# One schedule for attention and the LayerNorm stage: smaller K/V buffers, no barrier, LayerNorm scratch in the output buffer

**Profiler page.** One profiled execution on the slowest core, in us unless ns is written; L12 is line 12 of the kernel. 1 busy time (PEld: TensorE's weight loads), 2 busy tenths in 40 slices (PEclk: granted clock), 3 DMA queues, 4 the chain that ended last, 5 costly groups with the idle time before them and its releaser, 6 DMA issues.

```text
span 941.4 us, 15862 instructions; the slowest of 8 cores (926.7 to 941.4 us)
## 1 busy us (share of the span) xinstructions
PE 727.6 (77%) x4788; PEld 351.6 (37%) x4788; DVE 555.5 (59%) x960; ACT 509.4 (54%) x1100; POOL 363.1 (39%) x308
## 2 busy tenths in 40 slices
PE   0599989999797889887556756897897896677771
PEld 0244444555343444443212223444444453322220
DVE  1048566667679999899700124555855674376673
ACT  1255536555446666676522235755756577466553
POOL 3287756657234768677530000001101100033332
PEclk9799989999899888998657878798998965699997
DMA  9903030335420200200189455242202655234341
GB/s 170 158 12 45 1 46 1 46 45 70 67 42 4 45 2 1 46 1 1 25 150 183 120 113 153 81 102 46 46 12 37 97 122 176 68 139 152 135 157 68
DMA packets 43380, 70.32 MB, mean 75 GB/s; under 512 B 1952, under 2 KB 33696, under 8 KB 43040
## 3 DMA queue, kind: packets, MB, share of 16 engines
q0 software_dynamic: 32496, 32.52, 24.1%
q1 hardware_dynamic: 10800, 36.79, 11.7%
HBM read 93.43 MB, written 8.39 MB: 108 GB/s over the span
## 4 chain that ended last, share of the span: by engine, by line
PE 52%; DVE 15%; DMA 14%; issue 10%; ACT 6%; POOL 2%; DVEq 0%; ACTq 0%; POOLq 0%; SPq 0%
PE pb L312 23%; DMA xt<-xT 8%; PE pb L694 6%; DMA bias<-brow 5%; PE pb L861 4%; PE pb L314 4%; PE pb L775 3%; DVE st L589 3%; PE pb L494 3%; DVE s L593 3%; PE pb L489 2%; PE pb L798 1%; PE pb L581 1%; DVE stat L875 1%; DVE r L867 1%
## 5 line engine op out<-in xcount | busy, mean ns | idle before, releaser
L312 PE MATMUL pb<-w,xt 128*128 128x512 bf16 x1056 | 284.7, 418 | 72.0 <-DMA bias<-brow 36.3
L312 PEld LDWEIGHTS pb<-w,xt 128*128 128x128 bf16 x1056 | 103.8, 105 | 207.5 <-issue 124.8
L694 PE MATMUL pb<-xt,w 128*128 128x512 bf16 x320 | 87.6, 430 | 34.8 <-DMA xt<-xT 20.6
L789 DVE TENSOR_TENSOR p<-px,ebi 128x640 bf16<-128x640 f32 x96 | 79.8, 864 | 28.6 <-ACT px L785 21.4
L781 ACT ACTIVATE px<-pb 128x512 f32<-128x512 f32 x128 | 77.0, 602 | 34.2 <-PE pb L775 29.2
L861 PE MATMUL pb<-w,ot 128*128 128x512 bf16 x256 | 66.7, 408 | 28.7 <-ACT ot L853 23.8
L811 POOL TENSOR_TENSOR oa<-oa,sga 128x512 bf16<-128x512 f32 x16 | 19.8, 1237 | 162.6 <-DVE oa L806 122.6
L305 POOL DMA_DIRECT2D xt<-xT x20 | 18.7, 935 | 141.6 <-PE pb L775 51.6
L711 DVE CAST va<-pb 128x512 bf16<-128x512 f32 x20 | 13.8, 691 | 92.3 <-PE pb L314 92.3
L775 PE MATMUL pb<-qtg,kt 64*128 64x128 bf16 x688 | 52.9, 236 | 18.6 <-ACT px L785 16.8
L891 POOL TENSOR_TENSOR out<-rn,lnp_alias 128x1024 f32<-128x1024 f32 x16 | 37.6, 2348 | 74.7 <-DVE rn L889 74.7
(11 more groups left out here) (152 smaller groups left out, 1433.6 us busy)
## 6 DMA issues: line engine op xcount, KB each, us to landing
xt<-xT POOLq DMA_DIRECT2D x20, 1024.0 KB, 10.8
stg<-tabb SPq DMA_DIRECT2D x32, 448.0 KB, 3.9
w<-w_in POOLq DMA_DIRECT2D x9, 1024.0 KB, 22.7
xn_alias<-xN SPq DMA_DIRECT2D x16, 512.0 KB, 3.6
out<-out SPq DMA_DIRECT2D x16, 512.0 KB, 2.7
stg<-tabi SPq DMA_DIRECT2D x8, 320.0 KB, 7.8
w<-w_out POOLq DMA_DIRECT2D x2, 1024.0 KB, 9.5
lbl_alias<-lbl SPq DMA_DIRECT2D x1, 1024.0 KB, 6.5
```

Of the source, the lines that this page charges most:

```text
L312: ins = e.matmul(BB[bank][:, :], lhsT=XT[buf][:, k, tl * 128:(tl + 1) * 128], rhs=W[:, k, wslot * 512:(wslot + 1) * 512], start=(k == 0), ...
L694: ins = e.matmul(BB[bank][:, :], lhsT=W[:, k, wc0:wc0 + 128], rhs=XT[buf][:, k, :], start=(k == 0), stop=(k == 7))
L789: P.op("dve", lambda e, pb=pb, nj=nj, c0=c0, tabv=tabv, PX32=PX32: e.tensor_tensor(out=P16[pb][:, 0:nj * 128], in0=PX32[:, 0:nj * 128], in ...
```

**Old kernel.**

- measured time, median of 2 runs: 945.72 us (942.17 to 949.27)
- profiled execution, its own time: 942.95 us
- span of the profile (slowest core): 941.4 us
- busy over the span: PE, DVE, ACT, POOL: 77%, 59%, 54%, 39%
- busy from 810 to 820 us: PE, DVE, ACT, POOL: 8.07, 2.67, 2.33, 0.00 us
- busy from 860 to 870 us: PE, DVE, ACT, POOL: 6.72, 6.39, 7.22, 3.41 us
- busy from 930 to 942 us: PE, DVE, ACT, POOL: 0.00, 1.54, 1.64, 2.34 us

**Task.**

```python
h = jnp.einsum('btd,de->bte', x, w_in) + b_in
q_a, k_a, v_a, g_a, q_h, z_fwd, z_bwd, i_h, g_h = jnp.split(h, split_at, axis=-1)
o_a = neighbourhood_attention(heads_a(q_a), heads_a(k_a), heads_a(v_a), rpb)  # 8 x 16 window
o_a = o_a * jax.nn.silu(g_a)
...
o_h = o_fwd + o_bwd          # two HGRN2 scans, one per direction
...
y = jnp.einsum('bte,ed->btd', jnp.concatenate([o_a, o_h], axis=-1), w_out) + b_out
r = (DEEPNORM_ALPHA * x + y).astype(jnp.float32)
mu = jnp.mean(r, axis=-1, keepdims=True)
var = jnp.mean(jnp.square(r - mu), axis=-1, keepdims=True)
r = (r - mu) * lax.rsqrt(var + LN_EPS) * ln_gain + ln_bias
```

**Change tried.** The K and V buffers hold the 20 tiles that attention reads instead of all 24. The barrier before the last stage goes, with the reuse of attention's memory, so the scheduler orders attention and the last stage as one segment. The scratch of the LayerNorm is the output buffer itself, and the multiplication by the gain goes from VectorE to GpSimd.

```diff
-    KT = A("kt", [128, 4, NTOK], BF16)
-    VA = A("va", [128, NT * 8, 65], BF16)
+    KT = A("kt", [128, 4, 20 * 128], BF16)
+    VA = A("va", [128, 20 * 8, 65], BF16)
...
-            proj_t(7, 1, m4 * 128, KT[:, m4, g * 512:(g + 1) * 512], 4 + m4, f"KT{g}")
+            c0, c1 = (256 if g == 0 else 0), (256 if g == 5 else 512)
+            proj_t(7, 1, m4 * 128, KT[:, m4, g * 512 + c0 - 256:g * 512 + c1 - 256], 4 + m4, f"KT{g}", c0, c1)
...
-                                       lhsT=KT[p0:p0 + 64, m4, (T + j) * 128:(T + j + 1) * 128],
+                                       lhsT=KT[p0:p0 + 64, m4, (T + j - 2) * 128:(T + j - 1) * 128],
...
-    P.barrier()
-    A.reset(phase_mark)
 
     R32s = [A(f"r32{i}", [128, 1024], F32) for i in range(2)]
-    RN32s = [A(f"rn32{i}", [128, 1024], F32) for i in range(2)]
     OUT32 = [A(f"out{i}", [128, 1024], F32) for i in range(2)]
+    RN32s = OUT32
...
         P.op("act", lambda e: e.activation(out=RN32[:, :], in_=R32[:, :], func=AF.Identity, accum_out=STAT[:, 0:1]),
-             r=["R320_" + sx, "R321_" + sx], w=["RN32_" + sx, "STAT0_" + sx])
+             r=["R320_" + sx, "R321_" + sx], w=[f"OUT{xb}", "STAT0_" + sx])
...
-        P.op("dve", lambda e: e.tensor_tensor(out=RN32[:, :], in0=RN32[:, :], in1=LNP[:, 0:1024], op=ALU.mult),
-             r=["RN32_" + sx, "LNP"], w=["RN32_" + sx])
+        P.op("pool", lambda e: e.tensor_tensor(out=RN32[:, :], in0=RN32[:, :], in1=LNP[:, 0:1024], op=ALU.mult),
+             r=[f"OUT{xb}", "LNP"], w=[f"OUT{xb}"])
         P.op("pool", lambda e, xb=xb: e.tensor_tensor(out=OUT32[xb][:, :], in0=RN32[:, :], in1=LNP[:, 1024:2048], op=ALU.add),
-             r=["RN32_" + sx, "LNP"], w=[f"OUT{xb}"])
+             r=[f"OUT{xb}", "LNP"], w=[f"OUT{xb}"])
```

More of the change, by code:

```diff
@@ L688, in build_nc, with proj_t @@
     load_tab(EBI, d_tabi, 5, "EBI", sidx)
-    def proj_t(bank, buf, wc0, dst_fn, bias_col, keyw):
+    def proj_t(bank, buf, wc0, dst_fn, bias_col, keyw, c0=0, c1=512):
         def fn(e):
@@ L697, in proj_t @@
         P.op("pe", fn, r=[f"XT{buf}", f"W{wc0 // 512}"], w=[f"B{bank}"], est=1.8)
-        P.op("act", lambda e: e.activation(out=dst_fn, in_=BB[bank][:, :], func=AF.Identity,
+        P.op("act", lambda e: e.activation(out=dst_fn, in_=BB[bank][:, c0:c1], func=AF.Identity,
                                            bias=b_qk[:, bias_col:bias_col + 1]), r=[f"B{bank}", "CST"], w=[keyw])
@@ L710, in a1_group @@
             proj_n(2, 1, tl, 2, 0)
-            P.op("dve", lambda e, T=T: e.tensor_copy(out=VA[:, T * 8:(T + 1) * 8, 0:64], in_=B[2][:, :].rearrange("p (h c) -> p h c", h=8)),
+            P.op("dve", lambda e, T=T: e.tensor_copy(out=VA[:, (T - 2) * 8:(T - 1) * 8, 0:64], in_=B[2][:, :].rearrange("p (h c) -> p h c", h=8)),
                  r=["B2"], w=[f"VA{T}"])
@@ L798, in pv @@
                         ins = e.matmul(bk[:, hc:hc + 65], lhsT=P16[pb][:, idx * 128:(idx + 1) * 128],
-                                       rhs=VA[:, (T + j) * 8 + h, :], start=(idx == 0), stop=(idx == len(js) - 1))
+                                       rhs=VA[:, (T + j - 2) * 8 + h, :], start=(idx == 0), stop=(idx == len(js) - 1))
                     return ins
@@ L871, in c_tile @@
         P.op("act", lambda e: e.activation(out=RN32[:, :], in_=R32[:, :], func=AF.Identity, accum_out=STAT[:, 0:1]),
-             r=["R320_" + sx, "R321_" + sx], w=["RN32_" + sx, "STAT0_" + sx])
+             r=["R320_" + sx, "R321_" + sx], w=[f"OUT{xb}", "STAT0_" + sx])
         P.op("act", lambda e: e.activation(out=RN32[:, :], in_=R32[:, :], func=AF.Square, accum_out=STAT[:, 1:2]),
-             r=["R320_" + sx, "R321_" + sx, "RN32_" + sx], w=["RN32_" + sx, "STAT1_" + sx])
+             r=["R320_" + sx, "R321_" + sx, f"OUT{xb}"], w=[f"OUT{xb}", "STAT1_" + sx])
         P.op("dve", lambda e: e.tensor_scalar(out=STAT[:, 2:4], in0=STAT[:, 0:2], scalar1=1.0 / 1024.0, scalar2=None, op0=ALU.mult),
@@ L887, in c_tile @@
         P.op("act", lambda e: e.activation(out=RN32[:, :], in_=R32[:, :], func=AF.Identity, scale=STAT[:, 5:6], bias=STAT[:, 6:7]),
-             r=["R320_" + sx, "R321_" + sx, "STAT5_" + sx, "STAT6_" + sx, "RN32_" + sx], w=["RN32_" + sx])
-        P.op("dve", lambda e: e.tensor_tensor(out=RN32[:, :], in0=RN32[:, :], in1=LNP[:, 0:1024], op=ALU.mult),
-             r=["RN32_" + sx, "LNP"], w=["RN32_" + sx])
+             r=["R320_" + sx, "R321_" + sx, "STAT5_" + sx, "STAT6_" + sx, f"OUT{xb}"], w=[f"OUT{xb}"])
+        P.op("pool", lambda e: e.tensor_tensor(out=RN32[:, :], in0=RN32[:, :], in1=LNP[:, 0:1024], op=ALU.mult),
+             r=[f"OUT{xb}", "LNP"], w=[f"OUT{xb}"])
         P.op("pool", lambda e, xb=xb: e.tensor_tensor(out=OUT32[xb][:, :], in0=RN32[:, :], in1=LNP[:, 1024:2048], op=ALU.add),
-             r=["RN32_" + sx, "LNP"], w=[f"OUT{xb}"])
+             r=[f"OUT{xb}", "LNP"], w=[f"OUT{xb}"])
         tok = P.op("sp", lambda e, m=m, xb=xb: e.dma_start(out=d_out[m * 128:(m + 1) * 128, :], in_=OUT32[xb][:, :]),
```

**Outcome.** The kernel needs nearly the same time, 0.44% more.

The changed kernel took 950.18 us in the median (43 runs) against 946.07 us before (42 runs): a ratio of 1.0044, 95% interval 1.003 to 1.0057, so about 4 us slower. The medians count all runs; the ratio leaves out those in which a die showed a lower granted clock, seven runs of the changed kernel (968 to 993 us). The profiled execution after took 947.05 us, with a span of 945.5 us on its slowest core.

The account below looks back on a forecast made before the run. The prediction took the seam as on the path to the end, and the last stage as bound by statistics waiting on GpSimd. 945.7 - 7 + 5 + 1 was put at about 944, with side work 943 us; range 930 to 957.

Parts of the forecast that it names:

- The seam: Between attention and the last stage: without the barrier, first output matmuls start near 804 to 805, not 811.42; about 7 us less.
- The rest of the last stage cannot move into attention.: Beyond the first output matmuls, nothing moves earlier, because the last stage's banks are tied to the last heads in program order.
- The side work: Some side work of attention's last heads also moves earlier, taking the forecast from about 944 to 943 us.
- +0.3 us a tile, 5 us in all: Last stage: GpSimd's multiply and add end about 0.75 us later, against VectorE's freed 1.22 us; net cost over all tiles.
- The last tile's chain: End of the last stage: the final tile's chain gets 1.1 us longer; entered in the sum as +1.
- The store "just fits": Last stage: with scratch sharing the output buffer, a tile two later must wait for the store, which just fits.
- The strongest way to the other side, 966 us,: Last stage: statistics wait for both GpSimd instructions every tile and the store holds the buffer; 1.7 us a tile, 27 us.

**Why the prediction was wrong.**

**The outcome.** 943 us was forecast, 3 us faster (the terms 945.7 - 7 + 5 + 1 give 944.7, not 944); 950.18 us was measured, 4 us slower (ratio 1.0044). The range of 930 to 957 holds it, but the direction was wrong. Without the barrier, and with both other parts undone, the kernel took 938.24 us, 0.9869 of the time before (0.98 to 0.9937). The last stage (from a core's first output projection to its end, median of eight cores) gives more than that back: 129.9 us before, 144.3 after.

**Main cause.** Two parts of the change each slow the last stage, and without the barrier either is enough. Against the kernel with both undone, whose stage took 131.9 us, moving the multiplication by the gain to GpSimd, and nothing else, gave 143.3 us; sharing the scratch with the output buffer, and nothing else, gave 147.5. Both together gave 144.3. The costs do not add: each part alone makes a loop of 8.1 to 8.6 us a tile where the kernel before mostly ran at 7.0, and with both one loop of 16.1 us for two tiles runs through GpSimd's instructions and the store.

*The loop through GpSimd.* A tile's first statistic, a 128x2 instruction of VectorE, ends only when GpSimd's work on the tile before ends. So the loop is: normalisation on ScalarE, multiplication, GpSimd's add, the statistics of the next tile, its normalisation. Before the change one turn was 7.00 us with the multiplication at 1.23; with it on GpSimd at 2.36 a turn was 8.11. With the multiplication still on GpSimd and the statistics computed by ScalarE, where the first took 0.20 us beside GpSimd's add, a turn fell to 6.13 us, the stage from 143.3 to 116.7 us and the kernel from 950.38 to 925.73. The statistics behind the first took as long as on VectorE (1.84 us to the normalisation against 1.80), so the gain is the wait. GpSimd's extra work is not too long in itself; it costs because VectorE's statistics wait for it.

*The loop through the output buffer.* With the scratch in the output buffer a tile's first pass needs the store of the tile two before. In the changed kernel ScalarE waits 25.5 us for stores, and the chain that ended last runs through four GpSimd instructions, the store (2.62 us) and ScalarE: 16.1 us for two tiles. With the multiplication on VectorE, a third output buffer alone took the stage from 147.5 to 130.1 us. How much of this is the wait itself and how much the pairwise order that the scheduler makes of the dependence was not separated: with two buffers and the multiplication on VectorE the turn of the chain that was read has no store on it, only TensorE and VectorE working through pairs. With the barrier put back into the change the pairing is gone, ScalarE waits for no store, and the stage still takes 142.8 us, by the loop through GpSimd. So sharing was seen to cost only where one schedule orders both segments.

**Point by point.**

- *The seam: 7 us less.* Right in direction and about in size. The attention stretch (first K projection to first output projection) fell from 326.6 to 319.1 us, to between 315.2 and 323.4 in the other kernels without the barrier, and with the barrier put back into the change it was 330.3. In whole time that barrier is worth 0.76% of 946 us, 7 us (1.012 with it, 1.0044 without), though the intervals allow anything from nothing to twice that. The reason given, that the first output matmuls need the banks which the last exponential frees, does not hold: on the eight cores they started 1.4 to 2.6 us before that exponential began.
- *"The rest of the last stage cannot move into attention."* Wrong: the output projections of three tiles ran before the last attention matmul at 819.42 us, and the last attention product came 24 us after the first output projection (827.46 against 803.07). The side work for which 1 us was taken off did move in part: on the slowest core attention's last gate was computed 6.5 us before the last exponential began, where the kernel before computed it 2.6 us after. No run prices it.
- *+0.3 us a tile, 5 us in all.* This is the step that failed: the multiplication on GpSimd cost 11.4 us of the stage by itself, 0.7 a tile, and the stage of the whole change grew by 14.4, 0.9 a tile. The 0.3 was taken from two numbers, not worked out: GpSimd's pair ending 0.75 us later, and 1.22 us of VectorE set against it, as if VectorE's load set the pace. VectorE was busy 6.2 to 7.5 of every 10 us; the pace was one chain through three engines, and a multiplication in that chain costs 2.36 in place of 1.23 us wherever the freed time goes. Adding up the loop from the timeline before (7.00 us, with both the multiplication and the add in it) would have given 1.1 us a tile, 18 us over 16. That is above the 11.4 measured, since not every turn without the move is at its shortest: the mean before was 7.25.
- *The last tile's chain: 1.1 us.* Right: from the last normalisation to the end it took 9.5 us before and 10.6 with only the multiplication moved.
- *The store "just fits".* Wrong without the barrier: with two buffers and the multiplication on VectorE the dependence cost 15.6 us (147.5 against 131.9 with a scratch of its own). On top of the moved multiplication it cost 1.0 (144.3 against 143.3).
- *The strongest way to the other side, 966 us,* named both mechanisms and gave them 1.7 us a tile. The mechanisms were right, their price was 0.9, and they do not add. They should have been the likeliest case: the row with the statistic ending together with GpSimd's add stood in the timeline before the change.

VectorE's instruction held up by GpSimd is told by the Trainium skill in "SBUF — State Buffer", section "Who interferes with whom": the two engines share a pair of ports, given to one instruction as a whole, and the one that starts second waits until the first is done; an instruction of VectorE with two inputs in SBUF, or one in a mode that uses both ports, is concerned, and one with at most one SBUF input outside such a mode is not. The traces agree: the multiplication, with two inputs in SBUF, took 1.22 us by itself and 2.02 behind GpSimd's add, and the residual sum, which reads one operand from PSUM, took 0.69 us beside it. The 128x2 statistic took 0.17 us by itself and 2.21 behind the add; it has one input in SBUF, so by that page it would have to run in a mode that uses both ports, and no trace here shows the mode.

**What to carry to other kernels.**

Before moving an instruction to an idle engine, follow one full turn of the loop that sets the pace in the timeline and see whether the instruction is in it; an engine that is half idle can still be on that loop, and the time freed elsewhere bought nothing here. Look for a tiny VectorE instruction with a mean far above its shortest time that ends together with a GpSimd instruction: it ties GpSimd's work into the loop, and moving the tiny one off VectorE can be worth more than shortening the long one (950.38 to 925.73 us here, against 938.24 with the multiplication back on VectorE). A scratch that shares a buffer with a store makes the next user wait for the store; one more buffer in rotation removed that here (147.5 to 130.1 us of the stage). Two changes that each make a loop have to be undone together before the time shows it: undone one at a time the kernel took 951.57 and 950.38 us, together 938.24.

**What was not expected of the hardware.**

The stall fell on whichever VectorE instruction with all its operands in SBUF was issued behind GpSimd's: the first statistic in one order (1.85 us in the mean with the barrier put back), the last one in another (1.02 us in the changed kernel, where the first took 0.17), the 128x1024 multiplication in a third (1.64 us against 1.22). In the kernel before the add alone already did this, 1.16 us at the first statistic, so its own last stage had a gain in it that the profile's idle shares did not show: 116.7 us with the statistics on ScalarE, against 129.9 (131.9 without the barrier), even with the slower multiplication on GpSimd and four more small instructions a tile on ScalarE.
